# Attention stage: filler evictions one step later, and each piece multiplied directly behind its own scan

**Trace summary.** The page is one execution under the profiler, slowest core; times in us unless marked ns, Lnnn a source line. Parts: engine busy times, 40 slices in busy tenths (PEclk is TensorE's granted clock), DMA queues, the critical chain, the costliest instruction groups (busy, mean ns, idle before and its releaser), DMA issues.

```text
span 2149.9 us, 33614 instructions; the slowest of 8 cores (2098.8 to 2149.9 us)
## 1 busy us (share of the span) xinstructions
PE 1719.2 (80%) x8359; PEld 778.6 (36%) x8524; DVE 1392.1 (65%) x1591; ACT 949.4 (44%) x1613; POOL 642.6 (30%) x988
## 2 busy tenths in 40 slices
PE   4877799888988996989887776876777667898796
PEld 2433334333333443433333332333333223443342
DVE  3478688787875864654167766776866776663444
ACT  3566567666663212221365554655655551220202
POOL 3522211111104633133253232222213116634040
PEclk9989778898879998999999888998888879999998
DMA  8778786987766327767499689889989775227664
GB/s 200 146 137 145 124 154 119 159 147 146 133 152 161 52 33 188 252 187 178 149 146 151 127 144 152 157 138 146 155 152 156 143 138 123 30 33 157 187 176 147
DMA packets 461924, 307.50 MB, mean 143 GB/s; under 512 B 329776, under 2 KB 401456, under 8 KB 461744
## 3 DMA queue, kind: packets, MB, share of 16 engines
q1 hardware_dynamic: 373632, 214.35, 43.2%
q0 software_dynamic: 88112, 91.00, 29.4%
HBM read 218.17 MB, written 85.38 MB: 141 GB/s over the span
## 4 chain that ended last, share of the span: by engine, by line
PE 45%; DMA 20%; DVE 11%; issue 10%; ACT 6%; POOL 4%; SPq 3%; DVEq 1%; ACTq 0%; POOLq 0%; another core or an unknown queue 0%
PE psG L904 11%; DMA AT<-AS 10%; PE psO L969 7%; PE psG L912 5%; PE psG L1023 4%; DVE PS L1197 4%; PE psG L995 4%; DMA gates<-mst 3%; PE z L995 3%; PE z L1023 3%; PE z L928 3%; PE psG L895 3%; SPq L1467 3%; DMA o<-xp 2%; DMA xt<-xp 1%
## 5 line engine op out<-in xcount | busy, mean ns | idle before, releaser
L1197 DVE TENSOR_TENSOR_SCAN PS<-om 128x128 bf16<-128x128 f32 (+7 forms) x260 | 348.8, 1342 | 109.6 <-ACT om L1104 100.3
L904 PE MATMUL psG<-hT,W 128*128 128x512 bf16 (+1 forms) x1685 | 387.7, 375 | 16.5 <-DMA W<-w_h 9.8
L1104 ACT ACTIVATE om<-z 128x1024 f32<-128x1024 f32 (+7 forms) x404 | 317.2, 785 | 80.0 <-DVE PS L1197 55.8
L1197 DVE TENSOR_TENSOR_SCAN PS<-om,PS 128x1024 bf16<-128x1024 f32 x136 | 319.1, 2346 | 29.4 <-ACT om L1104 29.1
L1111 ACT ACTIVATE AS<-z 128x1024 bf16<-128x1024 f32 (+7 forms) x404 | 318.7, 789 | 8.0 <-DMA AT<-AS 8.0
L912 PE MATMUL psG<-hT,W 128*128 128x512 bf16 (+1 forms) x1126 | 281.5, 398 | 6.4 <-DVE GAT L1176 3.0
L928 PE MATMUL z<-kT,qT 128*128 128x512 bf16 (+3 forms) x630 | 187.6, 372 | 119.3 <-ACT AS L1111 105.5
L969 PE MATMUL psO<-AT,vtok 128*128 128x512 bf16 (+3 forms) x629 | 157.5, 404 | 101.0 <-DMA AT<-AS 99.0
L904 PEld LDWEIGHTS psG<-hT,W 128*128 128x128 bf16 x1728 | 158.6, 101 | 194.8 <-issue 70.1
L1210 DVE TENSOR_TENSOR AS<-AS,PS 128x1024 bf16<-128x1024 bf16 (+7 forms) x404 | 222.5, 551 | 0.4
L1347 POOL CAST kT<-kst 128x512 bf16<-128x512 f32 x64 | 58.3, 911 | 470.8 <-ACT kst L1073 470.8
(11 more groups left out here) (122 smaller groups left out, 2266.1 us busy)
## 6 DMA issues: line engine op xcount, KB each, us to landing
gates<-mst SPq DMA_DIRECT2D x128, 256.0 KB, 2.8
gt<-gates SPq DMA_DIRECT2D x64, 512.0 KB, 6.7
v_p<-vst POOLq DMA_DIRECT2D x64, 256.0 KB, 3.8
k_p<-kst SPq DMA_DIRECT2D x64, 256.0 KB, 3.4
o<-xp SPq DMA_DIRECT2D x32, 512.0 KB, 4.4
y_p<-o SPq DMA_DIRECT2D x32, 512.0 KB, 2.9
xt<-xp SPq DMA_DIRECT2D x28, 512.0 KB, 7.6
W<-w_h POOLq DMA_DIRECT2D x128, 96.0 KB, 5.9
```

Of the source, the lines that this page charges most:

```text
L904: ins = e.matmul(st.g.bank[:, 0:st.n], lhsT=Wh[st.u.slot][:, kc, j, :], rhs=hT[:, kc, st.t0:st.t0 + st.n], start=kc == 0, stop=kc == KC - 1)
L1104: e.activation(out=om[p.p % 2][:, 0:L], in_=zb[p.p % 2][:, 0:L], func=AF.Sigmoid, scale=-SCALE).then_inc(s_om, 1)
L1197: e.tensor_tensor_scan(out=P_[:, p.c1:p.c0:-1], data0=src_, data1=src_, initial=init, op0=ALU.mult, op1=ALU.bypass).then_inc(s_sc, 1)
```

**Old kernel.**

| | busy us | share |
|---|---|---|
| TensorE matmul | 1719.2 | 80% |
| VectorE | 1392.1 | 65% |
| ScalarE | 949.4 | 44% |
| GpSimd | 642.6 | 30% |

**Reference program.**

```python
h = rmsnorm(x, norm_g)
q, k, v, ga, u, gb, mg = split_proj(h, w_in)
z = einsum('bqhd,bkhd->bhqk', q, k) * 128 ** -0.5
log_beta = log_sigmoid(z)
log_1m = where(s < t, log_beta - z, 0)
after = cumsum(log_1m, reverse=True) - log_1m
a = where(s < t, exp(log_beta + after), 0)     # sigmoid(z) * product of the later (1 - sigmoid(z))
att = einsum('bhqk,bkhd->bqhd', a, v)
y_a = (att * silu(ga)) @ w_br_a
y_b = (pooled(u) * silu(gb)) @ w_br_b
y = rmsnorm(x + (sigmoid(mg_a) * y_a + sigmoid(mg_b) * y_b) @ w_out, final_g)
```

**Change tried.** In the list, a filler group's eviction no longer stands with its matmuls, but as a step of its own (`evict`) behind the logits and sigmoids of the next step. What follows an eviction (storing keys and merge gates, the gate's multiplication `gamul`), and the gate multiplication of `psO`, stands behind the scan, the multiplication and the transpose of that step; before, it stood ahead of the scan. The multiplication of a piece stands directly behind its own scan, where it stood behind the scan of the next piece; the transpose, and the value product that is placed by it, move ahead with it. The cast of keys by GpSimd moves with their eviction. `SAMPLES = "last"` keeps the new tokens with the second sequence, as before.

```diff
-KCAST = "pool"
+SAMPLES = "last"
+MULTIPLY = "own"
...
+    def flush_evictions():
+        while late:
+            late.pop(0)()
+    def flush_rest():
+        while later:
+            later.pop(0)()
+    def flush_late():
+        flush_evictions()
+        flush_rest()
...
+    def evict_later(st, *after):
+        def act():
+            if st.kind != "ga":
+                evicted(st.g)
+            add("evict", st=st)
+            later.extend(after)
+        late.append(act)
...
     def m_item(s, j, side, t0, n):
-        g = group("act")
         m = tick("ms") - 1
-        st = add("m", g=g, ...)
-        evicted(g)
-        late.append(lambda: add("mstore", st=st))
+        st = add("m", g=group("act"), ...)
+        evict_later(st, lambda: add("mstore", st=st))
...
-        late.append(mul)
+        evict_later(st, mul)
...
-                late.append(lambda: add("gate", ch=ch, n=tick("gate")))
+                late.append(lambda: later.append(lambda: add("gate", ch=ch, n=tick("gate"))))
                 if ch.c == NQ - 1 and ch.h + 2 < NH:
-                    late.append(lambda: v_load(s, ch.h + 2, ch.av))
+                    later.append(lambda: v_load(s, ch.h + 2, ch.av))
...
                 add("Z", p=nx, zfree=[])
                 add("S", p=nx)
...
-            flush_late()
+            flush_evictions()
...
             add("scan", p=p, keep=cy, prior=pv)
             clock += cost(p)
-            if j:
-                m = flat[j - 1]
+            if j or MULTIPLY == "own":
+                m = p if MULTIPLY == "own" else flat[j - 1]
                 plan_mult(m)
                 if m.final:
                     if TRANSPOSE == "dma":
                         tile_out(m.t)
...
+            flush_rest()
             drain()
             fill["col"] += cost(p)
             give(min(fill["n"], -(-fill["col"] * fill["n"] // fill["all"])))
```

More of the change, by code:

```diff
@@ L169, in add @@
         return st
+    SAM_NORM = 0 if SAMPLES == "both" and NSEQ == 2 else NSEQ - 1
+    if SAM_NORM < NSEQ - 1:
+        sam_heads = [range(0, 4), range(4, NH)]
+    else:
+        sam_heads = [range(0)] * (NSEQ - 1) + [range(NH)]
     units = []
@@ L219, in build_nc @@
     late = []
+    later = []
     tenant = {}
     ring = dict(n=3, at=0)
-    def flush_late():
+    def flush_evictions():
         while late:
             late.pop(0)()
+    def flush_rest():
[4 more added lines that the diff above has]
+        flush_rest()
     def group(eng):
@@ L272, in norm_run @@
             yield ("done", i - 1)
+    def evict_later(st, *after):
[5 more added lines that the diff above has]
+        late.append(act)
     def v_item(s, half, tt, ntok):
-        u = unit("v", s, half)
         g = group("act")
         v = tick("v") - 1
-        add("vproj", g=g, u=u, tt=tt, ntok=ntok, half=half, v=v, need=hT_at[(s, tt)])
-        evicted(g)
-        add("vstore", s=s, tt=tt, ntok=ntok, half=half, v=v, g=g)
+        st = add("vproj", g=g, u=unit("v", s, half), tt=tt, ntok=ntok, half=half, v=v, need=hT_at[(s if ntok == 128 else SAM_NORM, tt)])
+        evict_later(st, lambda: add("vstore", s=s, tt=tt, ntok=ntok, half=half, v=v, g=g))
     def q_item(s, h, tc):
-        g = group("act")
-        add("q", g=g, u=unit("h", s, h), h=h, t0=tc * 512, n=512, need=hT_at[(s, tc * 4 + 3)], dst=qT[h % 2][:, tc * 512:(tc + 1) * 512])
-        evicted(g)
+        st = add("q", g=group("act"), u=unit("h", s, h), h=h, t0=tc * 512, n=512, need=hT_at[(s, tc * 4 + 3)],
+                 dst=qT[h % 2][:, tc * 512:(tc + 1) * 512])
+        evict_later(st)
     def k_item(s, h, tc):
-        g = group("act")
         kc_ = tick("kc")
[L291 to L294, removed]
+        st = add("k", g=group("act"), u=unit("h", s, h), s=s, h=h, t0=tc * 512, n=512, need=hT_at[(s, tc * 4 + 3)], stage=kst[(kc_ - 1) % 2],
+                 kc=kc_, small=False, slot=(kc_ - 1) % 2, dst=kT[h % 2][:, tc * 512:(tc + 1) * 512])
+        evict_later(st, lambda: add("kstore", st=st))
     ga_ev = {}
@@ L305, in mul @@
             add("gamul", st=st)
-        late.append(mul)
+        evict_later(st, mul)
     def qs_item(s, h):
-        g = group("act")
-        add("q", g=g, u=unit("h", s, h), h=h, t0=T, n=DS, need=hT_at[(s, TT)], dst=qTs[h % 4][:, :])
-        evicted(g)
+        st = add("q", g=group("act"), u=unit("h", s, h), h=h, t0=T, n=DS, need=hT_at[(SAM_NORM, TT)], dst=qTs[h % 4][:, :])
+        evict_later(st)
     def ks_item(s, h):
[L314 to L318, removed]
+        st = add("k", g=group("act"), u=unit("h", s, h), s=s, h=h, t0=T, n=DS, need=hT_at[(SAM_NORM, TT)], stage=kss[h % 2], kc=None,
+                 ksc=tick("ksc"), small=True, slot=h % 2, dst=kTs[h % 4][:, 0:DS])
+        evict_later(st, lambda: add("kstore", st=st))
     def m_item(s, j, side, t0, n):
-        g = group("act")
         m = tick("ms") - 1
-        st = add("m", g=g, u=unit("m", s, j // 2), s=s, j=j, side=side, t0=t0, n=n, need=hT_at[(s, TT if n == DS else t0 // 128 + 3)], m=m)
-        evicted(g)
-        late.append(lambda: add("mstore", st=st))
+        st = add("m", g=group("act"), u=unit("m", s, j // 2), s=s, j=j, side=side, t0=t0, n=n,
+                 need=hT_at[(SAM_NORM, TT) if n == DS else (s, t0 // 128 + 3)], m=m)
+        evict_later(st, lambda: add("mstore", st=st))
     v_loads = {}
@@ L333, in build_nc, with head_items @@
     head_ready = {}
-    def head_items(s, h, with_s):
+    def head_items(s, h):
+        with_s = h in sam_heads[s]
         items = []
@@ L345, in head_items @@
         if with_s:
-            items.append(lambda: ga_item(s, h, T, DS, hT_at[(s, TT)]))
+            items.append(lambda: ga_item(s, h, T, DS, hT_at[(SAM_NORM, TT)]))
         final = items.pop()
@@ L350, in end @@
             final()
+            end_unit(("h", s, h))
             flush_late()
-            end_unit(("h", s, h))
             head_ready[(s, h)] = (now("ev_act"), now("kc"), now("ksc"))
@@ L355, in head_items, with v_items @@
         return items
-    def v_items(s, with_s):
+    def v_items(s):
+        with_s = 7 in sam_heads[s]
         items = [lambda tt=tt: v_item(s, 1, tt, 128) for tt in range(TT)]
@@ L419, in new_chunk, with head_pieces @@
         return ch
-    def head_pieces(s, h, with_s):
+    def head_pieces(s, h):
         own = []
-        pair = with_s and h % 2 == 1
+        pair = h % 2 == 1 and h in sam_heads[s]
         for c in range(NQ):
@@ L452, in plan_attention @@
         others = [[] for h in range(NH)]
-        vi = v_items(s, with_s)
+        vi = v_items(s)
         others[0], others[1] = vi[:len(vi) // 2], vi[len(vi) // 2:]
@@ L459, in plan_attention @@
         others[7] = mi
-        seq = [head_pieces(s, h, with_s) for h in range(NH)]
+        seq = [head_pieces(s, h) for h in range(NH)]
         flat = [p for own in seq for p in own]
@@ L522, in plan_attention @@
                 assert not fill["items"]
-                mine = head_items(s, h + 1, with_s) if h + 1 < NH else []
+                mine = head_items(s, h + 1) if h + 1 < NH else []
                 items = []
@@ L579, in plan_attention @@
             give(min(fill["n"], -(-fill["col"] * fill["n"] // fill["all"])))
[L580 to L583, removed]
+        if MULTIPLY == "next":
+            m = flat[-1]
+            plan_mult(m)
+            due.append((clock, lambda: tile_out(m.t)))
+            due.append((clock + LAG, lambda: plan_av(m.t)))
         while due or fill["items"]:
@@ L627, in plan_seq @@
             cl.append((T, DS, 1, False))
-        items0 = head_items(s, 0, ws)
+        items0 = head_items(s, 0)
         def v0(tt):
+            flush_late()
             v_item(s, 0, tt, 128 if tt < TT else DS)
@@ L635, in v0 @@
                 items0.pop(0)()
-                flush_late()
                 items0.pop(0)()
-                flush_late()
         if s == 0:
-            run = norm_run(new_norms(s, ws))
+            run = norm_run(new_norms(s, SAM_NORM == 0))
             done = -1
@@ L650, in plan_seq @@
         else:
-            for tt in range(TT + ws):
+            for tt in range(TT + (0 in sam_heads[s])):
                 v0(tt)
+        flush_late()
         end_unit(("v", s, 0))
@@ L680, in plan_seq @@
             end_unit(("g", s, 3 - gi))
-        nxt = norm_run(new_norms(s + 1, s + 1 == NSEQ - 1)) if s + 1 < NSEQ else iter(())
+        nxt = norm_run(new_norms(s + 1, s + 1 == SAM_NORM)) if s + 1 < NSEQ else iter(())
         merges = []
@@ L775, in new_norms @@
         return rs
+    zeroed = {}
     add("consts")
@@ L781, in build_nc @@
     for s in range(NSEQ):
-        add("histzero", n=tick("hz"), last=s == NSEQ - 1, pg=now("pg"), ph=now("hist"))
+        zeroed[s] = now("vz") + 1
+        add("histzero", n=tick("hz"), last=len(sam_heads[s]) > 0, vz=tick("vz", int(len(sam_heads[s]) > 0)), pg=now("pg"), ph=now("hist"))
         if s == NSEQ - 1:
@@ L1038, in scalar @@
         def scalar(e):
-            for st in plan:
```

(42 more changed lines are left out.)

**Estimate beforehand.** VectorE was taken to mostly pace attention: 165 us of its waiting saved against 100 us added for dependent multiplications, net some 65 us, of which 40 us was the likely gain: 2098 us, range 2035 to 2170.

**After the run.** Run time went down by 1.2%.

The changed kernel took 2112.5 us (median of 4 runs, 2109.05 to 2115.51), the kernel before 2141.36 us (median of 4, 2129.4 to 2144.67) on the same chip. The ratio is 0.9875, with a 95% interval of 0.983 to 0.992: faster by 1.25%, 29 us of the slowest core.

The account below looks back on a forecast made before the run.

Parts of the forecast that it names:

- VectorE mostly paces the loop: In attention: ScalarE's next `om` needs a buffer that a scan frees, and TensorE's logits wait for ScalarE in turn.
- 75 us to be hidden at `psO`: VectorE's 136.5 us wait before the gate multiplications of `psO`: a scan put first hides about 75 us.
- 90 us to go at `gamul`: VectorE's 106.0 us wait before `gamul`: with a scan and multiplication first, about 90 us go.
- Both gains put on VectorE's order: VectorE in attention: a scan and multiplication ahead of `psO`'s gates and `gamul` save together 165 us of waiting.
- 100 us for dependent multiplications: VectorE: each of 404 multiplications now needs the scan just before it, 0.25 us each, 100 us added.
- TensorE's waits for late transposes stay: TensorE in attention: these waits stay, since the value product keeps its distance behind the transpose; no size given.
- The way to the slower side: SyncE's queue: merge-gate stores delay 144 evictions 0.7 us each, 100 us; about 2175 us; slower by over 1%: chance 0.20.

**Why the prediction got the size and missed most of the reasons.**

2098 us was predicted and 2112.5 measured; 40 us of gain were forecast and 29 came. That the number came out so near is in part luck: some 11 us arise in a stage that the prediction did not look at, and several terms of its sum were not as it had them. "Full-clock cores" below are those with a mean granted clock of 0.918 or more; the kernel before took 2112.3 us on them, the changed one 2096.8.

**What made the kernel faster.** Two stages gained, each measured with the change in it alone. Ahead of attention, in norms and value projection, the late evictions alone brought the slowest core to 0.9949 of before, some 11 us: full-clock cores took 2100.8 us, and the first scan started 11 us earlier. There ScalarE's in-order eviction had waited for TensorE's value group, with the next norm behind it. In attention the change alone brought the slowest core to 0.9913, some 19 us. On single cores it is less: 7 us on full-clock cores (2105.5 us), 11 us if cores from 0.905 on are counted. It is the difference of two larger terms. Late evictions with VectorE's other work behind the scan brought the full-clock time, head included, down to 2076.1 us; multiplying each piece behind its own scan gave 21 us back, to 2096.8 (on the slowest core the two ratios, 0.9842 and 0.9875, lie within each other's intervals). Why the slowest of eight cores gained more in attention than the mean is not settled. In that kernel none of 80 cores had a mean granted clock under 0.905; it was 9% of them in the kernel before beside it and 13% with the part ahead of attention alone, in the runs that the ratios compare. Why fewer fall is open too.

**VectorE mostly paces the loop.** The sum was made of VectorE's time, on this ground, and it did not hold for the kernel before. In the chain of work that ended last VectorE had 11% of the span there and its scans 4%, TensorE 45% and DMA 20%. Scans of the kernel before also waited 129.4 us for `om`, so their data was not already there each time. Only with each piece multiplied behind its own scan did the scans reach 12 to 16% of that chain, in all four kernels that have it; in the six others they stayed at 4 to 6%. The chain is one path through the work and is read off a profile, so it supports this account without proving it.

**75 us to be hidden at `psO`.** The prediction put the gate's multiplication behind a scan and took the part of its wait that the scan covers as gained. This step failed. The wait did fall, by more than that, from 136.5 to 30 us. But it wasn't worth its length: with the gates alone moved behind the scan it fell by 96 us on core 7, while the waits for `om` and for `gamul` rose by 30 and 50 us, and full-clock cores took 8 us less. With the whole change but the gates ahead of the scan again, such cores took 2091.8 us, no more than with them behind. Adding waits up was wrong: VectorE had several waits in one cycle of pieces, and taking one away let it arrive earlier at the next.

**90 us to go at `gamul`.** They were 25: 106.0 to 80.6 us. The page's 106.0 us hold one wait of over 40 us just ahead of the second sequence's attention, where the change puts no scan in front. Only some 60 us of it were ever in reach.

**Both gains put on VectorE's order.** The prediction gave the gain to VectorE passing a scan first, and had no term for ScalarE's late evictions. With VectorE's other work alone moved behind the scan the kernel took 2109.7 us on full-clock cores, 2.6 less than before; with the evictions alone, in both stages, 2159.3, 47 more. Only together do they gain. A late eviction makes `gamul` wait (188.0 us against 92.3 on core 7) unless a scan goes first. A scan going first finds its `om` late (188.4 us against 120.2), and less so where the evictions are late as well (161.9).

**100 us for dependent multiplications.** The prediction gave each of 404 multiplications 0.25 us for now needing the scan just before it. The mechanism was right, the size 75 us: 42.6 us of idle (0.105 us each) and 32 us more busy time (1424.5 us against 1392.1), since the 0.08 us of overlap went. The gap of 0.17 us each had been taken from waits of VectorE on itself that were long enough to be listed. In the whole change this order cost 21 us on full-clock cores, alone in the kernel before 11 us.

**TensorE's waits for late transposes stay.** They didn't. They fell from 99.0 to 45.5 us on the profiled cores, and from 97.3 to 48.7 us on core 7 where each piece is still multiplied behind the next scan. With only VectorE's other work moved behind the scan they stayed at 88.8 us on core 7, with only the evictions moved at 96.9. The prediction had looked only at the distance in the list, not at when the engines get there.

**The way to the slower side.** The rival was that stores of merge gates, now behind the transposes on SyncE's queue, hold ScalarE 0.7 us more at each of 144 evictions. They do hold it longer, 111.5 us against 84.6 on the profiled cores, 0.19 us each. Over all eight cores the mean went from 86 to 101 us, 0.10 us each.

**What the prediction did not see.** The stage ahead of attention, which the edit of the value items changes too; and that in the profiled execution before four cores were at a clock of 0.81 for some 270 to 280 us each. Its slowest core took some 45 us longer than its undisturbed ones.

**What to carry to other kernels.**

- Waits on one engine in a software pipeline are not a sum to be collected. Move one alone and see whether the others grow before giving it a price; here 96 us less at one wait bought 8 us. Look first at how much of the chain that ended last the engine has: VectorE's scans had 4 to 6%.
- Where an in-order engine evicts for a filler, try the eviction one step after the filler, and move whatever consumes it back by a step with it. Here one without the other was 47 us slower or worth 3 us, and both were worth 36 us, some 11 of them ahead of the loop. Where an engine is on the chain, don't put a dependent pair of instructions side by side if other work could stand between: here that took 0.19 us per piece.
- An order that a helper sets acts in every stage that calls it. Compare the starts of the stages first; it is the cheapest way to see where time comes from. With eight cores, look at each one's granted clock before any explanation, and try more than one bound when you pick cores by it: here 0.905 instead of 0.918 made 11 us out of 7.

**What the runs showed of the hardware that was not expected.**

- A clock held at 0.81 (in 2 us slices, from 320 to 376 us without a break, TensorE 99% busy), with a group of 8 matmuls at 2.27 us instead of 1.89. In the profiled execution before it took in cores by pairs, 2 with 3 and 4 with 5, at the same stretches of time, about 275 to 375 us and 525 to 575 us among them, with the neighbour pairs at up to 1.00. In other runs whole groups of four had a low mean clock as often as one pair.
- Cores with some 270 to 280 us at 0.81 took 2137.9 to 2149.9 us, those with less than 10 us 2098.8 to 2121.0 us.
- Over 56 runs of the kernel before, a quarter of all cores had a mean granted clock under 0.905; of the changed kernel, in 4 runs, none. Four runs don't settle whether the change keeps cores out of it.
- On VectorE, a bf16 multiplication behind a foreign scan started 0.08 us before the scan's end, and one that needs the scan 0.10 us after it, in nearly all of some 395 pairs alike.
